# First block of a two-block transformer forward: scale's modulation units as TensorE products, modulation units, sigmoids and norm halves in another order

## The diff under test

Layer 0 makes vector 1 (scale) on TensorE: `unit_product` multiplies each 128x128 tile of the four units by a column of `cact`, 16 matmuls for a unit, summed in PSUM with the bias added by a product with the identity. VectorE keeps vector 0. The tokens are turned and modulated bank by bank of both tiles. The ring's units of modulation stand behind other splits; four of six sigmoids are made in the last two steps of the heads' loop; at the other norms VectorE finishes the first half of tile 0 before it modulates the second, and ScalarE's split of the second unit stands later.

```diff
--- before.py
+++ after.py
@@ -69,11 +69,11 @@
 
 ADA = 4
 AHEAD = 2 * ADA + 1
-GATE_AT = (2, 3, 4)
-NORM_AT = (10, 12, 13, 15, 16, 17, 21, 22)
-FF_AT = tuple(S_FF + 2 + 2 * i for i in range(12))
+GATE_AT = (4, 5, 6)
+NORM_AT = (9, 10, 11, 12, 13, 14, 15, 16)
+FF_AT = tuple(S_FF + i for i in (2, 4, 6, 8, 10, 11, 12, 14, 16, 18, 20, 22))
 AFTER = {s: AHEAD + i for i, s in enumerate(GATE_AT + NORM_AT + FF_AT + (S_DOWN + 6,))}
-assert AHEAD % RAW == 0 and max(AFTER) == S_DOWN + 6 and len(AFTER) == 6 * ADA and max(FF_AT) == S_DOWN
+assert AHEAD % RAW == 0 and max(AFTER) == S_DOWN + 6 and len(AFTER) == 6 * ADA and max(FF_AT) < S_DOWN
 
 
 def ring_order():
@@ -885,11 +885,10 @@
                     for t in range(NT):
                         root(NORM1 + t, t, t + 1)
                         scale_rows(NORM1, t)
-                    act.wait_ge(*acc_done.at(0, 2))
+                    act.wait_ge(*acc_read.at(0, 2))
                     split(0)
-                    for t in range(NT):
-                        for h in range(2):
-                            high_tile(X_NORM1 + 2 * t + h, t, h)
+                    for b in range(4):
+                        high(X_NORM1 + b, xt_hi[:, 2 * b:2 * b + 2, :])
                     split(1)
                 else:
 
@@ -897,12 +896,12 @@
                     square(0)
                     root(NORM1, 0, 1)
                     scale_rows(NORM1, 0)
-                    split(1)
                     act.wait_ge(*x_final.at(l, 0))
                     square(1)
-                    for h in range(2):
-                        high_tile(X_NORM1 + h, 0, h)
+                    high_tile(X_NORM1, 0, 0)
                     root(NORM1 + 1, 1, 2)
+                    split(1)
+                    high_tile(X_NORM1 + 1, 0, 1)
                     scale_rows(NORM1, 1)
                     for h in range(2):
                         high_tile(X_NORM1 + 2 + h, 1, h)
@@ -922,6 +921,11 @@
                             act.activation(gl[:, t, 0:D], u[:, t, 0:D], ACT.Square).then_inc(sq_done.sem, 1)
                     if s == 6:
                         root(QK, 0, 2 * NT * HEADS)
+                def sigmoid(i):
+
+                    act.wait_ge(*pair_free[(5 + i) % 2].at(l, 2 * ((5 + i) // 2) + 2))
+                    act.activation(gl[:, :, COLS * i:COLS * (i + 1)], gl[:, :, COLS * i:COLS * (i + 1)], ACT.Sigmoid).then_inc(gates_ready.sem, 1)
+
                 for i in range(12):
                     split(10 + i + 2)
                     if i % 2:
@@ -949,12 +953,14 @@
 
                         act.wait_ge(*pt_done.at(l, h + 1))
                         act.activation(pt[:, :], mp[:, 2, 0:3 * P], ACT.Copy).then_inc(pt_taken.sem, 1)
+                    if i >= 10:
+                        for g in range(2):
+                            sigmoid(2 * (i - 10) + g)
                 high(X_POOL, bt_hi[:, 0:2, :])
                 high(X_CONV, bt_hi[:, 2:4, :])
                 for i in range(6):
-
-                    act.wait_ge(*pair_free[(5 + i) % 2].at(l, 2 * ((5 + i) // 2) + 2))
-                    act.activation(gl[:, :, COLS * i:COLS * (i + 1)], gl[:, :, COLS * i:COLS * (i + 1)], ACT.Sigmoid).then_inc(gates_ready.sem, 1)
+                    if i >= 4:
+                        sigmoid(i)
                     if i == 1:
                         for b in range(2):
                             high_plain(2 + b, X_ATT + b, bt_hi[:, 4 + 2 * b:6 + 2 * b, :])
@@ -970,12 +976,12 @@
                 square(0)
                 root(NORM2, 0, 1)
                 scale_rows(NORM2, 0)
-                split(S_FF + 1)
                 act.wait_ge(*x_final.at(l, 3))
                 square(1)
-                for h in range(2):
-                    high_tile(X_NORM2 + h, 0, h)
+                high_tile(X_NORM2, 0, 0)
                 root(NORM2 + 1, 1, 2)
+                split(S_FF + 1)
+                high_tile(X_NORM2 + 1, 0, 1)
                 scale_rows(NORM2, 1)
                 for h in range(2):
                     high_tile(X_NORM2 + 2 + h, 1, h)
@@ -1301,7 +1307,7 @@
                         if k == 0:
                             lk(ins)
                     ins.then_inc(early_read, 1)
-                    dve.wait_ge(early_read, n + 1)
+                    dve.wait_ge(early_read, n + 1 if n < ADA else n + 1 - ADA)
                     if n < RAW:
                         dve.sem_inc(raw_read[n].sem, 1)
                     if i == ADA - 1:
@@ -1334,7 +1340,10 @@
                     else:
                         c = MOD_COL[vec]
                         src = gp[:, 0, vec, 0:KD] if l == 0 and vec < 2 else mp[:, MOD_BANK[vec], c:c + KD]
-                        dve.tensor_tensor(modc[:, vec, :], src, pcol[:, l, KD * vec:KD * (vec + 1)], ALU.add).then_inc(mod_taken.sem, 1)
+                        if l == 0 and vec == 1:
+                            dve.tensor_copy(modc[:, vec, :], src).then_inc(mod_taken.sem, 1)
+                        else:
+                            dve.tensor_tensor(modc[:, vec, :], src, pcol[:, l, KD * vec:KD * (vec + 1)], ALU.add).then_inc(mod_taken.sem, 1)
 
                 def norm_columns(i, vec, l=l):
 
@@ -1379,15 +1388,14 @@
                 def norm_tail(f0, i, vec, rows, sq, next_split):
 
                     modulated(f0, i, vec, 0, 0)
+                    mean_square(sq, 1)
+                    low_tile(f0, 0, 0)
+                    rsqrt(rows + 1, 1, 2)
                     modulated(f0, i, vec, 0, 1)
-                    low_tile(f0, 0, 0)
-                    mean_square(sq, 1)
                     low_tile(f0, 0, 1)
-                    rsqrt(rows + 1, 1, 2)
                     next_split()
                     for h in range(2):
                         modulated(f0, i, vec, 1, h)
-                    for h in range(2):
                         low_tile(f0, 1, h)
 
                 def low(f, hi, lo):
@@ -1557,27 +1565,43 @@
                     dve.wait_ge(csig_ready, 1)
                     lk(dve.tensor_tensor(cact[:, :], mp[:, 2, 0:KD], csig[:, :], ALU.mult))
                     early_ada(0)
-                    early_ada(1)
                     dve.wait_ge(params_t, LAYERS)
                     for i in range(LAYERS):
                         dve.tensor_copy(pcol[:, i, :], mp[:, i, 0:PC_ROWS]).then_inc(params_ready, 1)
                     dve.wait_ge(params_ready, LAYERS)
-                    early_ada(2)
                     for t in range(NT):
                         mean_square(0, t)
                     for t in range(NT):
                         rsqrt(NORM1 + t, t, t + 1)
-                    for n in range(3, 2 * ADA):
+                    for n in range(1, ADA):
                         early_ada(n)
                     take_mod(0)
                     take_mod(1)
                     norm_columns(0, 0)
+
+                    def normed(b):
+                        f = X_NORM1 + b
+                        bank_done(f)
+                        for k in range(2):
+                            c = 2 * b + k
+                            ins = dve.tensor_scalar(ft[:, f % 2, T * k:T * (k + 1)], mp[:, b, T * k:T * (k + 1)],
+                                                    scol[:, 0, c:c + 1], modc[:, 0, c:c + 1], ALU.mult, ALU.add)
+                            if k == 0:
+                                lk(ins)
+                        ins.then_inc(ft_ready.sem, 1)
+
+                    def low_bank(b):
+                        low(X_NORM1 + b, xt_hi[:, 2 * b:2 * b + 2, :], xt_lo[:, 2 * b:2 * b + 2, :])
+
+                    normed(0)
+                    normed(1)
+                    low_bank(0)
                     split(0)
-                    modulated(X_NORM1, 0, 0, 0, 0)
-                    for t, h in ((0, 1), (1, 0), (1, 1)):
-                        modulated(X_NORM1, 0, 0, t, h)
-                        low_tile(X_NORM1, *((0, 0), (0, 1), (1, 0))[2 * t + h - 1])
-                    low_tile(X_NORM1, 1, 1)
+                    low_bank(1)
+                    normed(2)
+                    normed(3)
+                    low_bank(2)
+                    low_bank(3)
                     split(1)
                     early_ada(2 * ADA)
                     dve.wait_ge(params_in, PARAMS)
@@ -1594,7 +1618,7 @@
                         rope()
                     if 5 <= s < 9:
                         qk_norm_rope(s - 5)
-                    if s == 7:
+                    if s == 9:
                         take_mod(2)
 
                 dve.wait_ge(*pair_free[0].at(l, 6))
@@ -2144,6 +2168,21 @@
                 mm.then_inc(acc_read.sem, 1)
 
 
+            def unit_product(vec, i):
+
+                pe.wait_ge(early_in[ADA * vec + i], 16)
+                w = early(ADA * vec + i)
+                if i == 0:
+
+                    pe.matmul(gp[:, 0, vec, 0:KD], ident[:, :], pcol[:, 0, KD * vec:KD * (vec + 1)], start=True, stop=False)
+                for k in range(2):
+                    j = 2 * i + k
```

(30 more changed lines are left out.)

## The computation

```python
c_act = silu(c)                                     # one vector of 1024
def hybrid_layer(x, ...):
    mod = c_act @ w_ada + b_ada                     # w_ada is 1024 x 6144: shift, scale, gate, twice
    sh1, sc1, g1, sh2, sc2, g2 = split(mod, 6)      # vectors 0 to 5 of the kernel
    h = rmsnorm(x, norm1_w) * (1 + sc1) + sh1
    u = h @ w_in                                    # 1024 x 5632: q, k, v, pool, conv, three gates of 1024
    # qk norm and rotary, 8 causal heads, a pooling branch, a short convolution branch
    y = sum(sigmoid(gate_b) * (branch_b @ p_b))     # three branches
    x = x + g1 * (y @ w_out)
    h = rmsnorm(x, norm2_w) * (1 + sc2) + sh2
    return x + g2 * ((silu(h @ w_gate) * (h @ w_up)) @ w_down)
```

## Baseline

| what | value |
|---|---|
| time, median of 3 runs | 1791.11 us (1787.89 to 1794.01) |
| the profiled execution's own time | 1795.38 us |
| its span | 1793.6 us |
| PE busy | 1581.0 us (88%) |
| PE weight loads busy | 1088.6 us (61%) |
| DVE busy | 938.0 us (52%) |
| ACT busy | 620.4 us (35%) |
| DMA | 427.65 MB, mean 238 GB/s |
| first products of w_in begin at | 52.99 us of the span |
| DVE units of modulation in the ring (L1225) | 69 instructions, 88.5 us busy, mean 1282 ns |
| DVE lower halves of weights (L1315) | 132 instructions, 289.5 us busy, mean 2194 ns |

### One profiled run, no edit

The page is one execution under the profiler, slowest core; times in us unless marked ns, Lnnn a source line. Parts: engine busy times, 40 slices in busy tenths (PEclk is TensorE's granted clock), DMA queues, the critical chain, the costliest instruction groups (busy, mean ns, idle before and its releaser), DMA issues.

```text
span 1793.6 us, 18858 instructions
## 1 busy us (share of the span) xinstructions
PE 1581.0 (88%) x7463; PEld 1088.6 (61%) x7463; DVE 938.0 (52%) x1402; ACT 620.4 (35%) x881; POOL 49.8 (3%) x66
## 2 busy tenths in 40 slices
PE   2799988999889998899979995999996996799985
PEld 2687767888768776788868874333334875433331
DVE  4897667765478666764556665110006675311102
ACT  2354444433345444443425651111114472111111
POOL 2000000000000000000020200000000010000000
PEclk9999999999989998999989897999998998899998
DMA  9576534876466543575646425999994516599994
GB/s 338 197 236 213 185 119 168 307 244 242 164 216 241 200 164 128 172 235 169 219 128 204 129 83 200 377 409 409 409 400 144 167 48 247 200 409 409 409 409 190
DMA packets 149963, 427.65 MB, mean 238 GB/s; under 512 B 8104, under 2 KB 16544, under 8 KB 149872
## 3 DMA queue, kind: packets, MB, share of 16 engines
q1 hardware_dynamic: 146192, 417.43, 63.6%
q0 software_dynamic: 3456, 8.87, 1.8%
q10 hardware_dynamic: 224, 0.07, 0.0%
HBM read 425.30 MB, written 1.05 MB: 238 GB/s over the span
## 4 chain that ended last, share of the span: by engine, by line
PE 43%; DVE 7%; SPq 6%; DMA 3%; issue 1%; ACT 1%; DVEq 0%
PE gp L2164 11%; PE gp L2553 9%; PE gp L2372 9%; SPq L734 6%; PE gp L2572 4%; PE mp L2593 2%; DMA raw_more<-in_exp_w_up 2%; PE gp L2538 2%; PE mp L2427 1%; PE mp L2426 1%; PE mp L2391 1%; DVE stats L1706 1%; PE mp L2415 1%; PE mp L2435 1%; DMA raw<-in_w_in 1%
## 5 line engine op out<-in xcount | busy, mean ns | idle before, releaser
L1315 DVE TENSOR_TENSOR wlo<-raw,whi 128x2048 fp32r<-128x2048 f32 (+1 forms) x132 | 289.5, 2194 | 206.5 <-ACT whi L842 205.2
L2164 PE MATMUL gp<-whi,xt_hi 128*128 128x512 f32 (+1 forms) x800 | 320.1, 400 | 31.9 <-DVE xt_lo L1376 20.5
L842 ACT ACTIVATE whi<-raw 128x2048 fp32r<-128x2048 f32 (+1 forms) x132 | 242.2, 1835 | 300.0 <-PE gp L2164 188.1
L2164 PE MATMUL gp<-wlo,xt_hi 128*128 128x512 f32 (+1 forms) x800 | 312.9, 391 | 0.0
L2164 PE MATMUL gp<-whi,xt_lo 128*128 128x512 f32 (+1 forms) x800 | 312.5, 391 | 0.0
L2164 PEld LDWEIGHTS gp<-whi,xt_hi 128*128 128x128 f32 x800 | 155.4, 194 | 72.2 <-DVE xt_lo L1376 15.9
L2164 PEld LDWEIGHTS gp<-whi,xt_lo 128*128 128x128 f32 x800 | 155.4, 194 | 31.4
L2164 PEld LDWEIGHTS gp<-wlo,xt_hi 128*128 128x128 f32 x800 | 155.7, 195 | 30.0 <-issue 1.0
L2031 DVE TENSOR_SCALAR pr<-slots,key,dg 128x128 f32<-128x128 f32 x64 | 19.3, 344 | 260.5 <-PE gp L2583 260.5
L2372 PE MATMUL gp<-whi,xt_hi 128*128 128x512 f32 (+1 forms) x224 | 86.2, 385 | 6.0 <-DVE xt_lo L1751 3.1
L1225 DVE SCALAR_TENSOR_TENSOR acc<-raw,cact,acc 128x1024 f32<-128x1024 f32 x69 | 88.5, 1282 | 2.5 <-DMA raw<-in_w_ada 1.1
(11 more groups left out here) (390 smaller groups left out, 2356.0 us busy)
## 6 DMA issues: line engine op xcount, KB each, us to landing
raw<-in_w_in SPq DMA_DIRECT2D x60, 1024.0 KB, 5.5
raw<-in_w_ada SPq DMA_DIRECT2D x42, 1024.0 KB, 5.5
raw_deep<-in_exp_w_down SPq DMA_DIRECT2D x36, 1024.0 KB, 16.9
raw_deep<-in_exp_w_gate SPq DMA_DIRECT2D x30, 1024.0 KB, 14.4
raw_deep<-in_exp_w_up SPq DMA_DIRECT2D x30, 1024.0 KB, 16.8
raw<-in_w_gate SPq DMA_DIRECT2D x20, 1024.0 KB, 5.1
raw<-in_w_up SPq DMA_DIRECT2D x20, 1024.0 KB, 5.1
raw<-in_w_down SPq DMA_DIRECT2D x20, 1024.0 KB, 5.0
```

What stands on the lines that cost most here:

```text
L842: act.activation(slot(whi, s % SPLIT, units, cols), slot(raw, g % RAW, units, cols), ACT.Copy).then_inc(hi_done.sem, 1)
L1315: dve.tensor_tensor(slot(wlo, s % SPLIT, units, cols), slot(raw, g % RAW, units, cols), slot(whi, s % SPLIT, units, cols).bitcast(F32), AL ...
L2164: mm = pe.matmul(gp[:, q % 2, t, 0:wide], a[:, chunk, ts], w[:, unit, c0:c0 + wide], start=first and n == 0 and m == 0, stop=last and n == ...
```

## Expected

The prediction took the serial chain ahead of layer 0's first weight product to set the end. Terms +12.8, -4, -2.7, -4, -6 and +3 summed to -1 us: no change likeliest, 1790 us, range 1779 to 1801.

## Measured

Change in run time: +0.53%.

The changed kernel takes 1803.4 us (median of 7 runs, 1799.39 to 1805.85) against 1794.01 us before (median of 7 runs taken beside them): ratio 1.0053, 95% interval 1.0038 to 1.0067, slower by about 9.4 us. It lies outside the forecast range.

The account below looks back on a forecast made before the run.

Parts of the forecast that it names:

- -16.7 us of gains: Terms meant to give time back: -4 for first splits, -2.7 at down, -4 at three norms, -6 for merging.
- The start: Layer 0: TensorE makes vector 1's four units at 7.1 us each, sum ends at 60.6 us, +12.8 us after norm saving.
- The whole of it reaches the end: Start of layer 0: the serial chain ahead of the first weight product sets the end; +12.8 us counted.
- the order of the banks: Norm at the start of layer 0: going bank by bank saves about 1.5 us.
- Units away from the first splits: Modulation units leave the first splits: less VectorE work ahead of the 3.1 us wlo wait, some slow clock after; -4 us.
- No unit at the start of down: Start of down: without a modulation unit there the 3.6 us wait for at_lo shortens, -2.7 us.
- First half of tile 0 earlier: Three norms: finishing tile 0's first half earlier moves products about 1.3 us at each, -4 us.
- Sigmoids and no units in the last heads, merging earlier: Last heads: sigmoids in ScalarE's idle time and no units let merging start earlier, -3 us in each layer, -6.
- Units behind splits 9 to 11 collide with the qk norm: Units behind splits 9 to 11 collide with the qk norm on VectorE, +3 us over two layers.
- The way to a slower end that the prediction named: Merging stays bound by VectorE's multiplications, crowded qk stage costs 3 us per layer: 1799 us; slower by over 0.3%: chance 0.28.

## Review

### Why the prediction was wrong

The main cause of the slower time is the start of layer 0. Scale's four units as one-column products keep TensorE busy for 27.6 us at its slow clock, and the first product of w_in begins 14.5 us later. Undoing only the start brings the kernel to a ratio of 0.9996 of the kernel before; putting only the new start into the kernel before gives 1.0067. The second cause is eight units of modulation crowded behind splits 9 to 16: with them behind their old splits the ratio falls from 1.0053 to 1.0021, and with the start as before from 0.9996 to 0.9957.

The prediction had the start right. The step that failed is what all other parts were to give back: -16.7 us of gains and +3 us of loss, together -13.7 us, where the kernel with the start alone undone shows -0.7 us. Most of the error lies in moving the eight units, which with the early sigmoids was forecast at -6 + 3 = -3 us and measured 6 to 7 us of loss by the ratios; the other gains were forecast at -10.7 us and measured 7.7 us.

Point by point:

- *The start: a unit of 16 one-column products at 7.1 us, vector 1's sum ending at 60.6 us, +12.8 us.* Right in mechanism and size. Units took 6.87 us (20.62 / 3) and 6.96 us, the sum ended at 61.35 us. By ratios the start is worth +0.57 to +0.67 per cent, 10 to 12 us. The inference that one-column work does not keep the clock up came from eight transposes that ran slowly behind such work in the kernel before; the windows of the changed kernel show it outright, a granted clock of 0.50 throughout.
- *The whole of it reaches the end.* Right by the ratios. In the profile of the kernel with the new start alone the first product came 13.5 us later and the turning of gates and pooling inputs 9.9 us later, so 3.5 us came back in between, among other things by a wait for wlo of 2.3 us instead of 3.1 us with less slow clock behind it. The forecast had counted 1.5 us of this, for the order of the banks. At the end the loss was 12.2 us of medians (ratio 1.0046 to 1.0089).
- *Units away from the first splits, -4 us.* About right. From the first product of w_in to the turning of gates and pooling inputs layer 0 took 78.91 us before and 76.00 us with the start and the units of vectors 3 and 4 as before; with the new start it took 75.37 us when nothing else was changed and 72.98 us when all but the units of vectors 3 and 4 was. That is 2.9 and 2.4 us. In layer 1, which was not priced, the same pairs are 77.88 and 74.65 us, 74.25 and 74.88 us, which tell nothing: 77.88 and 74.25 us are the same code.
- *No unit at the start of down, -2.7 us.* Right, somewhat larger: the wait fell from 3.6 to 0.6 us, and the stretch from the fifth to the last turning of `ab` in layer 0 from 22.99 to 18.72 us, which includes slow clock behind the old wait. In layer 1 that wait was 0.7 us before and after.
- *First half of tile 0 earlier, -1.3 us at each norm.* Little over half of it. The wait ahead of tile 0 fell from 3.66 to 2.79 us, but at the second norm waits of 0.89 and 0.39 us for wlo followed. From the first turning of the norm to the first turning of `ab` it was 42.20 us before and 41.45 us after.
- *Sigmoids and no units in the last heads, merging earlier, -3 us in each layer.* The sigmoids' half was wrong in its mechanism, the units' half was right and under-priced. The stretch of branches and merging took 29.19 us before, 30.74 us after and 30.81 us with the sigmoids put back. (The 1.5 us are not the edit's: the kernel before took 30.84 us for it in layer 1, where part of its products ran at the slow clock.) ScalarE's gates were never what TensorE waited for there: its waits in the stretch are for VectorE's multiplications (1.5 us for gl and 1.5 us for u, before as 1.5 and 1.9). From the turning of gates and pooling inputs to the first turning of the merged rows the two layers took 117.69 and 119.74 us before, 114.46 and 114.83 us after, 114.89 and 114.41 us with the sigmoids put back, and 120.33 and 121.35 us with the eight units at their old places. So the units out of the last heads gave all of the 8.1 us.
- *Units behind splits 9 to 11 collide with the qk norm, +3 us over two layers.* The collision was named, its price was far too low. From the first product of w_in to the turning of gates and pooling inputs the changed kernel took 80.38 and 80.95 us, with the old places 72.98 and 74.88 us: 7.4 us and 6.1 us lost (6.3 and 6.9 us with the start as before). The wait for grow is 5.7 and 4.5 us (5.8 and 5.8 us in a second profile), and TensorE's clock falls behind it: the 16 transposes that follow took 3.65 us, against 1.94 us when the wait was 0.5 us.
- *What the eight units cost on balance.* By the ratios old places are worth 0.32 per cent (with the new start) and 0.39 per cent (with the old), about 6 to 7 us. The landmarks just given, one execution each, leave only 1.0 us of loss over two layers in either pair. The profiled executions with the old places were 3.6 and 5.5 us above the medians of their kernels, those with the crowded units 0.7 us above and 3.8 us below, which is as much as the difference; where that scatter lies was not found. So the sign is shown and the size, between 1 and 7 us, stays open.

So the forecast was +12.8 - 16.7 + 3 = -1 us, and by the ratios it was about +11 for the start, -7.7 for all that was meant to give time back (measured by keeping only those parts: 0.9957), and +6 to +7 for the crowding, net of what it gave in the heads. I added five gains, most of them priced at the full wait or more, and set against them one loss priced well below the work that was moved. The way to a slower end that the prediction named (merging bound by VectorE's own multiplications, 3 us of crowding in each layer, 1799 us) pointed the right way in both parts; it was given as the less likely one, and it too held the crowding too cheap.

The price was there to be read. Before the change VectorE was busy for 34.98 of the 40 us from 70 to 110 us, so it had 5.0 us to spare there, and for 24.48 of the 25 us from 100 to 125 us, ahead of the turning of q and k. Behind splits 2 to 11 stood four units of modulation before and six after, three of them behind splits 9 to 11, where one stood before, beside the last steps of the qk norm. Two more units are 5.2 us of work: nothing to spare is left, and the last unit of them and the reading of vector 2's sum into `grow` fall just before the turning of q and k.

The Trainium skill, page "TensorE: Matmul & The Clock Gate", section "What's actually happening", says that the throttled state is the default and that activity releases it. The trace agrees for dense products: the first ones at 67.45 us start 0.43 us apart, those after 71.3 us 0.23 us apart. For one-column products it shows no release: 31 us without a gap stayed at 0.50, and there the measurement decides.

### What to carry to other kernels

Matrix-vector work put on TensorE costs by its number of 128x128 tiles (here 16 tiles in 6.9 us, against 2.6 us of VectorE for the same unit), and here all 31 us of it ran at the slow clock. It would pay only where TensorE would idle anyway and the sum still ends before VectorE's would have; here it ended 15.1 us after. Before work is moved in time to "earlier", add up the busy time of the receiving engine over exactly those steps: an engine that is nearly full turns each moved piece into a wait for its last result. Price a gain by the stretch it should shorten, from landmark to landmark, not by the wait it removes, and test combined changes part by part: here a gain of 0.43 per cent was hidden under two losses. And compare medians before landmarks of single profiles: two executions of the same code differed by 3.6 us in one stretch of 75 us.

### What the runs showed of the hardware

- TensorE's granted clock stayed at 0.50 (1.2 GHz) through 27.6 us of one-column float32 products (128 records, each with a weight load) and 3.5 us of a like sum between them, without a gap; a record came every 0.215 us (20.62 / 96).
- The pace is the surer sign of the clock than the granted clock in the record. In the kernel before, the record reads 1.00 from 10 to 74 us, though its one-column sum of 16 records took 3.57 us (3.55 us at a recorded 0.50 in the changed kernel), and its first products of w_in started 0.43 us apart until 58.3 us and 0.23 us apart after.
- The clock also fell while one-column products ran and TensorE was busy without a gap. In the kernel before, behind the heads (from 213.58 us on, 32 records):

```profile
213.00:216.00 3.00, 3.00 (x27) 3.00 (x27) 2.58 (x4) 0.02 (x1) 0.00 (x0) 0.93 1.05 392
216.00:219.00 3.00, 3.00 (x14) 3.00 (x15) 0.24 (x3) 0.00 (x0) 0.00 (x0) 0.50 0.98 340
```

- The same work can be slow in one execution and fast in another. At the opening of the second block the 16 transposes of x, all products of 164 columns (0.21 us apart, 10.3 us) and the first wide ones ran at 0.50, 16 us in all (942.34 to 958.7 us), in one execution of the changed kernel:

```profile
950.00:954.00 4.00, 4.00 (x21) 4.00 (x20) 1.59 (x2) 1.91 (x1) 0.00 (x0) 0.50 0.98 346
954.00:958.00 4.00, 4.00 (x16) 3.61 (x16) 3.04 (x7) 1.59 (x2) 0.00 (x0) 0.50 1.04 395
958.00:962.00 4.00, 4.00 (x18) 3.23 (x17) 0.83 (x6) 2.97 (x5) 0.00 (x0) 0.91 0.62 226
```

In another of the same kernel the clock was up 6 us after the first transpose (946.09 to 951.9 us), and the products of 164 columns then ran 0.11 us apart:

```profile
948.00:952.00 4.00, 4.00 (x21) 3.89 (x20) 3.39 (x5) 3.40 (x4) 4.00 (x7) 0.51 0.51 34
952.00:956.00 4.00, 4.00 (x38) 4.00 (x38) 2.71 (x2) 2.11 (x2) 0.19 (x1) 1.00 0.83 279
```

- The two stretches differ by 5 us (53.80 against 48.79 us for the same work). The Trainium skill, page "TensorE: Matmul & The Clock Gate", section "What's actually happening", calls the moment at which the clock rises variable from run to run, and these two executions agree with it. What decides it in one execution was not tried.
- A wait of 5.7 us of TensorE had a tail: 16 transposes behind it took 3.65 us instead of 1.94 us, and the granted clock was 0.50 from 138 to 142 us.
